# A hybrid decoder layer on eight cores: the last tile's output projection placed behind four down chunks

## The edit

The output projection of tile 3 moves from the point ahead of the second half of tile 2's last down stage to the point behind the first four of that half's eight down steps. While it is laid down, the queue `slow`, which holds the squares of tile 2's final norm, gives out nothing. As a side effect the three weights of the second down half are now asked for ahead of the four of the projection. The statistics step of the mixer's norm for tile 1, second sub-tile, is held for six matmul steps where it was three. The input projection of a sub-tile now counts as over when both its parts have been laid down; the `glus` that ends it always stands behind its `pins`, so that the mark falls in the same place.

```diff
@@ squares
-            q.push(Step("nst", j, s, {"f": f}), 3 if f in ("mix", "ffn2") and 0 < j + (f == "ffn2") < NTILE else 1)
+            q.push(Step("nst", j, s, {"f": f}), 6 if (f, j, s) == ("mix", 1, 1) else
+                   3 if f in ("mix", "ffn2") and 0 < j + (f == "ffn2") < NTILE else 1)
@@ ffn
         for dg in range(2):
-            if dg == 1 and amid is not None:
-                amid()
             w = self.dn(f, 1, dg)
             for s in subs(j):
+                if dg == 1 and s == len(WIDTHS[j]) - 1 and amid is not None:
+                    self.slow.rate, rate = 0, self.slow.rate
+                    amid()
+                    self.slow.rate = rate
                 for dl in range(4):
                     self.down(f, j, s, 1, w, dg * 4 + dl, dl, 4)
@@ glus
         if chunks[-1] == CC - 1:
+            self.proj_part(j, s)
+
+    def proj_part(self, j, s):
+
+        self.parts[(j, s)] = self.parts.get((j, s), 0) + 1
+        if self.parts[(j, s)] == 2:
             self.passed.add(("proj", j, s))
             for q in (self.norms, self.slow):
                 self.tick_queue(q)
```

More of the change, by code:

```diff
@@ L149, in __init__ @@
         self.wuse = {}
+        self.parts = {}
     def add(self, kind, j, s=None, **a):
```

## The computation

```python
x = x + 0.5 * swiglu(rmsnorm(x, ffn1_norm), ffn1_w_gate, ffn1_w_up, ffn1_w_down)
h = rmsnorm(x, mix_norm)
a, g, p = split(h @ w_in)                       # 512, 512, 512 channels
u = silu(layernorm(causal_depthwise_conv(a * sigmoid(g), width=31)))
conv_out = u @ conv_pw
pool_out = per_group(trailing_mean(p, 2/4/8/16) - p) @ pool_w * pool_scale
x = x + concat(conv_out, pool_out) @ w_out
x = x + 0.5 * swiglu(rmsnorm(x, ffn2_norm), ffn2_w_gate, ffn2_w_up, ffn2_w_down)
return rmsnorm(x, final_norm)
```

## The kernel as it stood

| what | before |
|---|---|
| median of three runs | 2290.01 us |
| time of the profiled execution | 2288.77 us |
| its span (slowest core) | 2287.2 us |
| TensorE busy | 2221.4 us, 97% |
| VectorE busy | 1396.3 us, 61% |
| ScalarE busy | 630.2 us, 28% |
| share of TensorE in the chain that ended last | 93% |

### Profiler output for the unedited kernel

One profiled execution on the slowest core, in us unless ns is written; L12 is line 12 of the kernel. 1 busy time (PEld: TensorE's weight loads), 2 busy tenths in 40 slices (PEclk: granted clock), 3 DMA queues, 4 the chain that ended last, 5 costly groups with the idle time before them and its releaser, 6 DMA issues.

```text
span 2287.2 us, 34536 instructions; the slowest of 8 cores (2283.1 to 2287.2 us)
## 1 busy us (share of the span) xinstructions
PE 2221.4 (97%) x11330; PEld 1119.9 (49%) x11485; DVE 1396.3 (61%) x1922; ACT 630.2 (28%) x1105; POOL 166.6 (7%) x255
## 2 busy tenths in 40 slices
PE   6999999999899999999999999999999999999998
PEld 3666654444556666444444444444444444444445
DVE  3222577886569888761258988874245888654214
ACT  4112433114621042341232113234133201433012
POOL 1131102100001310120010000020000000001000
PEclk9999999999999999999999999999999999999999
DMA  8989856723448893433361222443221122124423
GB/s 133 202 144 210 146 102 121 147 74 88 130 93 134 158 214 104 128 120 114 108 194 57 80 73 78 126 131 116 69 93 56 63 71 83 62 65 111 121 70 77
DMA packets 146651, 255.49 MB, mean 112 GB/s; under 512 B 24368, under 2 KB 93360, under 8 KB 146480
## 3 DMA queue, kind: packets, MB, share of 16 engines
q0 software_dynamic: 93104, 87.94, 23.4%
q1 hardware_dynamic: 53088, 165.24, 23.0%
q10 hardware_dynamic: 288, 0.10, 0.0%
HBM read 234.06 MB, written 65.08 MB: 131 GB/s over the span
## 4 chain that ended last, share of the span: by engine, by line
PE 93%; DVE 3%; issue 2%; ACT 1%; DMA 1%; DVEq 0%; POOL 0%; SPq 0%; ACTq 0%; POOLq 0%
PE bank L816 91%; PE bank L873 2%; DVE hT L1060 1%; DMA wr<-ffn_w_up 1%; PE bank L881 0%; DMA x<-xT 0%; DVE psc L1144 0%; DVE x L1107 0%; DVE x L1115 0%; DVE ub L1125 0%; DVE lnT L1207 0%; DVE x L1084 0%; ACT tmpf L969 0%; ACT sq L924 0%; ACT L994 0%
## 5 line engine op out<-in xcount | busy, mean ns | idle before, releaser
L816 PE MATMUL bank<-hT,wr 128*128 128x512 bf16 (+1 forms) x7102 | 1411.8, 358 | 22.3 <-DVE hT L1060 15.8
L816 PEld LDWEIGHTS bank<-hT,wr 128*128 128x128 bf16 x7200 | 701.5, 98 | 724.0 <-issue 30.7
L816 PE MATMUL bank<-actT,wr 128*128 128x512 bf16 (+2 forms) x3213 | 617.4, 352 | 2.2
L1095 DVE TENSOR_TENSOR actT<-bank,tmpf 128x512 bf16<-128x512 f32 (+1 forms) x396 | 251.4, 635 | 479.0 <-PE bank L816 423.6
L1178 DVE SCALAR_TENSOR_TENSOR cacc<-ub,vecs_sb,cacc 128x1024 f32<-128x1024 bf16 (+1 forms) x432 | 541.9, 1282 | 0.0
L966 ACT ACTIVATE tmpf<-bank 128x512 f32<-128x512 f32 (+1 forms) x396 | 217.8, 551 | 1111.0 <-PE bank L816 1084.6
L816 PEld LDWEIGHTS bank<-actT,wr 128*128 128x128 bf16 x3256 | 316.8, 97 | 297.7 <-issue 1.9
L1115 DVE SCALAR_TENSOR_TENSOR x<-bank,x 128x512 f32<-128x512 f32 (+2 forms) x296 | 182.4, 619 | 216.8 <-PE bank L816 215.5
L1060 DVE SCALAR_TENSOR_TENSOR hT<-x,vecs_sb,rst 128x512 bf16<-128x512 f32 (+1 forms) x216 | 136.4, 691 | 13.6 <-ACT rst L954 13.5
L924 ACT ACTIVATE sq<-x 128x512 bf16<-128x512 f32 (+2 forms) x192 | 96.0, 551 | 114.6 <-DVE x L1115 86.2
L1290 POOL DMA_DIRECT2D outT<-x x56 | 30.2, 542 | 1060.0 <-DVE x L1084 1056.4
(11 more groups left out here) (78 smaller groups left out, 682.5 us busy)
## 6 DMA issues: line engine op xcount, KB each, us to landing
wr<-wc_ffn_g SPq DMA_DIRECT2D x60, 512.0 KB, 4.6
wr<-wc_ffn_u SPq DMA_DIRECT2D x60, 512.0 KB, 4.7
wr<-wc_ffn_d SPq DMA_DIRECT2D x48, 512.0 KB, 4.1
x<-xT POOLq DMA_DIRECT2D x48, 256.0 KB, 17.3
wr<-ffn_w_gate POOLq DMA_DIRECT2D x19, 512.0 KB, 10.8
wr<-ffn_w_up POOLq DMA_DIRECT2D x19, 512.0 KB, 11.9
wc_ffn_g<-wr SPq DMA_DIRECT2D x18, 512.0 KB, 6.8
wc_ffn_u<-wr SPq DMA_DIRECT2D x18, 512.0 KB, 6.8
```

The lines of the kernel that those rows point to most:

```text
L816: ins = pe.matmul(bank(u)[:, 0:n], lhsT=l, rhs=r, start=(i == 0), stop=(i == len(pairs) - 1))
L1095: dve.tensor_tensor(out=actT[:, a["fl"], sl], in0=bank(a["u2"])[:, 0:n], in1=tmpf[a["t"] % NTMP][:, 0:n], op=ALU.mult).then_inc(s_ac, mark ...
```

## On the chip

The edit hardly moved the run time (-0.45%).

The changed kernel took 2279.23 us as the median of its runs, with a lowest run of 2278.76 us. The kernel before took 2290.01 us in the runs shown ahead of the prediction, and its lowest run is 2288.85 us. Comparing runs in which no die was slowed down (one of the first three runs of the kernel before had one, and so had some later runs of either kernel), the ratio is 0.9955, with a 95% interval of 0.9943 to 0.9968. That is 10 us faster.

A forecast was written before the change was run, and what follows sets the result against it. TensorE was taken to bound the kernel, so the change was priced by its few waits. The terms summed as -10.4 + 5.5 - 2 = -7 us, giving 2283 us, between 2278 and 2289.

The forecast's parts named there:

- the sum itself: Whole kernel: -10.4 + 5.5 - 2 = -7 us, for the layer norm's wait, late weights and statistics step.
- the term for the late weight: Start of tile 3's feed-forward block: slots free only at the last down step; loss about 5.5 us.
- The wait for the layer norm: Tile 3's projection, sub-tile 1: four down steps cover the 7.39 us wait and lower clock behind it; gain about 10.4 us.
- The statistics step: Before the residual add at 595.74: three projection steps come first, the bank ring lets about two through; gain about 2 us.

The follow-up runs named there:

- the move alone: The whole change, but with the statistics step of the mixer's norm held for three matmul steps as before: 2282.55 us against 2289.24 us, ratio 0.9982.

## Looking back

### Which steps of the prediction held, and which failed

The forecast was 2283 us, 7 us faster than before. The measured 2279.23 us lies inside the range of 2278 to 2289 us and within 2% of the time before, but the saving was 10 us.

The main cause of the outcome: four down steps of TensorE now stand between the last layer norm's statistics and the projection that needs its output, and the squares of tile 2's final norm are held back while the projection is laid down. The stretch from those statistics to tile 3's first up step fell from 61.6 to 51.9 us, 9.7 us. With the move and its hold alone it was also 51.9 us, and with only the statistics step of the mixer's norm changed it stayed at 61.9 us.

Two steps failed. The first is the sum itself: the prediction added three terms for the places that the diff touches and put everything else at nothing, without a reason. In its place the runs showed 1.6 us of gain in the rest of the kernel, in the mean of six cores. The second is the size of the term for the late weight: it counted 5.5 us and 4.3 us were measured. One condition was also left out: the down steps cover the wait only together with the hold.

- **The wait for the layer norm.** The prediction counted 10.4 us: the 7.39 us wait, and matmuls at the lower of the clock's two levels behind it (1.2 and 2.4 GHz). It gave those matmuls 6.6 us, where its two ends, 2003.95 and 2010.45, give 6.5 us. Measured: 9.7 us as a mean of six cores. In two of them, where the clock stayed low longest, it was 10.2 and 10.3 us, and in the other four 9.2 to 9.4 us. The wait and the low clock are both gone from this stretch. The margin was larger than expected. The prediction set 9.5 us of down steps against a wait of 7.4 us, which leaves 2.1 us. After the change the last output of the layer norm was done at 1996.55 us and the sub-tile that needs it began at 2002.99 us, 6.4 us later. Some 4 us of this come from the norm's chain itself, from its first statistics matmul to its last output: 22.6 us in the slowest core before, 18.6 us in the slowest core after. ScalarE had five of the projection's squares to do inside that chain before, and one after. That these squares and their adds are what made the chain longer is argued from the order in the traces.
- **The hold.** The prediction didn't count it, and its reason for the gain, that the down steps cover the wait, isn't enough by itself. With the hold taken out the kernel took 2294.45 us, 15 us more than with it and slower than before. The final norm's squares and adds then alternate with the projection's own on two engines that each work in order. One turn takes 2.77 us against 1.73 us for a projection step, and the stretch takes 65.9 us. The forecast came near the time only because the change has the hold.
- **The late up weight.** The prediction counted a loss of 5.5 us: 3.5 us of wait and 2 us of low clock. Measured as a mean of six cores: 4.3 us, of which 2.7 us are the wait. The reason was right. With the projection's weights asked for first, the up weight wasn't late, and a down weight was, by 3.69 us. The size was too high because four of the eight cores waited 1.8 or 1.9 us only and were granted full clock behind it. In the other four, which waited 2.6 to 3.5 us, the 177 matmuls behind the wait took between 39.6 and 41.1 us in place of 38.3 us.
- **The statistics step.** The prediction counted a gain of 2 us, with two projection steps let through before the banks run out. Measured: 2.4 us, and two steps are what the timeline shows. Half of it is waiting (between 560 and 640 us one core idled 4.9 us where it had idled 6.1 us), and half is a higher granted clock, which the prediction didn't name here. With this part alone the kernel took 2286.91 us, ratio 0.9988 (0.9978 to 0.9999).
- **What the sum put at nothing.** The three terms come to -7.8 us as measured, against -6.9 us as forecast. The stretches that the diff doesn't touch add -1.6 us. Beside 0.5 us more at the start they have three parts.
  - Near 990 us TensorE waits 3.9 us for the layer norm's statistics both before and after. Before, all eight cores were granted less than full clock behind this wait, and after only two of eight, which is worth 1.5 us of the mean. With the move alone it was eight of eight. In the four kernels that have the later statistics step it was 16 of 32 cores, so this comes with the statistics step. In the three others of these four the stretch fell by 1.1 to 1.2 us, so some of the 1.5 us is the luck of one execution. That the step does it by bringing the wait 2.4 us earlier, and not otherwise, is argued and was not tried.
  - Near 1762 us the clock fell in two of the eight cores after, in one or two cores of each of the four kernels of the experiments, and in none before. It cost 1.7 us in each of the two. This is most of the 0.8 us that the long stretch behind 990 us took more.
  - From the last matmul to the end of the kernel it took 1.4 us less. This goes with how far apart two neighbouring cores end, as the last section shows.

On a clock that falls in some cores and not in others, the Trainium skill, in "TensorE: Matmul & The Clock Gate", section "What's actually happening", says that the hardware's activity window runs free and that one kernel meets a different number of slow matmuls from run to run. The traces agree as far as they go: of the eight cores of the changed kernel, with one program and one wait of 3.9 us near 990 us, two were granted less than full clock and six were not.

On the weight, the Trainium skill, in "DMA: Bandwidth & Descriptors", section "Rules for kernel authors", advises to issue a transfer early, compute, and wait for it late. The trace agrees: three loads were issued at the last down step before and after, and only after was one of them needed at once, which cost a wait of 3.14 us in the slowest core.

### What to carry to other kernels

When work is put between a producer's chain and its consumer, ask what that work itself puts into the in-order queues of the other engines. Here its by-products, eight squares and seven adds, had to be held back, or they would have turned 10 us of gain into 5 us of loss. When the order of stages changes, walk through the ring of weight slots as well: the weight that takes the slot of the last matmul can't be there for the next one. And before a wait is priced, look at the clock behind other waits that stay: a shift of some microseconds can change what they cost.

### What the runs showed of the hardware

The same load, issued at the same step, kept TensorE waiting between 1.8 and 3.5 us in the cores of the changed kernel, and what the clock did behind it differed too. Window from 2030 to 2042 us, cores 0, 1 and 3 (the granted clock is the number behind the five busy times):

```profile
2030.00:2042.00 12.00, 10.17 (x47) 4.65 (x49) 6.22 (x11) 5.36 (x8) 0.00 (x0) 1.00 0.32 117
...
2030.00:2042.00 12.00, 8.49 (x28) 3.23 (x27) 4.48 (x8) 4.24 (x6) 0.00 (x0) 0.72 0.40 132
...
2030.00:2042.00 12.00, 10.28 (x48) 4.68 (x49) 6.26 (x11) 5.36 (x8) 0.00 (x0) 1.00 0.32 119
```

Core 1 waited 3.5 us and was granted 0.72 as the mean of the window. Cores 0 and 3 waited 1.9 us and were granted full clock. The length of the wait doesn't settle it, though. With the move alone, cores 3 and 6 waited 3.7 and 3.6 us at the same place and kept full clock, while core 1, which waited 4.2 us, was granted 0.86 in the window from 2034 to 2046 us. Near 1762 us no wait in the changed kernel was longer than 0.9 us. Still two cores were granted 0.86 in the window from 1758 to 1770 us, and the other six full clock, with the same waits.

In these two kernels, how late the weight is goes with the neighbouring core. The table has, for each pair of cores, when each began to wait for its up weight and how long, in us. All times are counted from the core's own first instruction, and the distances below take the cores to start together.

| pair | changed kernel | move alone |
|---|---|---|
| 0 and 1 | 2029.8: 1.9, 2030.3: 3.5 | 2034.0: 1.8, 2034.6: 4.2 |
| 2 and 3 | 2034.2: 1.8, 2029.8: 1.9 | 2034.5: 1.8, 2036.3: 3.7 |
| 4 and 5 | 2031.8: 2.6, 2031.7: 3.1 | 2032.9: 1.8, 2036.1: 2.1 |
| 6 and 7 | 2029.7: 1.8, 2031.5: 3.3 | 2035.3: 3.6, 2034.4: 1.9 |

Where the two are 3.2 us or more apart, both wait 1.8 to 2.1 us. Where they are 0.4 to 1.8 us apart, the earlier one waits 1.8 or 1.9 us and the later one 3.3 to 4.2 us. Where they are level, both are late. Without the hold this doesn't show: the cores waited 2.3 to 3.7 us there, also when the pair was 4.6 us apart. In the changed kernel the late load draws the two cores of a pair apart: over the compared runs their spans differ by 1.3 us on average before and by 4.5 us after.

The end of the kernel shows the same pairs. In five of the 24 pairs of the six traces the two cores ended their last matmul within 1.4 us of each other, and they took 10.1 to 11.0 us from its start to their end. In the other 19 pairs, 2.1 us or more apart, they took 7.7 to 9.5 us. Three of the five are in the kernel before, and one is in the changed kernel (cores 4 and 5, its slowest). The correlation of that time with the distance (taken as at most 5 us) is -0.96 for these pairs, and -0.2 to -0.4 when the same cores are paired in three other ways. That the two cores of a pair share a path to memory would explain both, but no run tested it.
